# The opening loads in another order, and the folds of w_out moved out of the v stage

### What does this kernel compute?

```python
c_act = silu(c)
shift, scale, gate = split(c_act @ w_ada + b_ada, 3)         # w_ada: 1024 x 3072
h = rms_norm(x, norm_g) * (1 + scale) + shift                # x: 4096 x 1024 for each core
a, a_glu, a_gate, u, v, b_gate = split(h @ w_in, 6)          # w_in: 1024 x 6144
ya = conv31(a * sigmoid(a_glu)) + conv_b                     # depthwise, centred, along the sequence
ya = silu(layer_norm(ya)) * silu(a_gate)
yb = u * (w_s @ layer_norm(v) + b_s) * silu(b_gate)          # w_s: per head, chunks of 128 positions
out = rms_norm(x + gate * (concat(ya, yb) @ w_out), final_g) # w_out: 2048 x 1024
```

### What does the change do?

w_ada is loaded and summed in 16 half-width pieces (six buffers) instead of 8 full-width ones, the shift half first. The casting loads of wa wait for ten of these pieces instead of for the statistics of four tiles of x; x tiles 4 and 5 are loaded once the first GLU unit is done; x, the transposes and the casting loads run one half block less ahead, and other tables two half blocks later. In the second pass the folds go from q = 2 of the v stage and c = 2 of the u stage to c = 4 and c = 6 of the u stage. v and the convolution get fixed PSUM banks in the v stage, and the ring goes on from bank 2 behind it. In the third pass two blocks of gates are computed ahead instead of one, and each later block of gates behind the output tiles.

```diff
-        self.at[key] = [(b, self.fills[b]) for b in range(self.p, self.p + k)]
-        for m, b in enumerate(range(self.p, self.p + k)):
+        self.use(key, self.p, k)
+        self.p += k
+
+    def use(self, key, first, k=1):
+        self.at[key] = [(b, self.fills[b]) for b in range(first, first + k)]
+        for m, b in enumerate(range(first, first + k)):
             self.fills[b] += 1
             self.history[b].append((key, m))
-        self.p += k
...
     P.take(("xt", 0), 2)
-    P.take(("xt", 1), 2)
     P.take(("mod",))
     for hb in range(NHALF):
         for n in range(4 * hb, 4 * hb + 4):
             P.take(("z", n), 2)
-            if n == 4 * hb + 1 and hb + 2 < NHALF:
-                P.take(("xt", hb + 2), 2)
-        if hb == 4:
+            if n == 4 * hb + (hb > 0) and hb + 1 < NHALF:
+                P.take(("xt", hb + 1), 2)
+        if hb == 6:
             P.take(("colsum",), 2)
-        if hb == 10:
+        if hb == 12:
             P.take(("gatebc",), 2)
     for i in range(NB):
         for q in range(4):
-            P.take(("v", i, q), 2)
+            P.use(("v", i, q), (0, 2, 4, 0)[q], 2)
             for k in conv_at[("v", i, q)]:
-                P.take(("cv", k))
+                P.use(("cv", k), 6 + k % 2)
+        P.p = 2
         for c in range(8):
             if c:
                 P.take(("sp", i, c - 1))
@@ -133,15 +136,20 @@
             for k in conv_at[("u", i, c)]:
                 P.take(("cv", k))
         P.take(("sp", i, 7))
-    for i in range(-1, NB):
+    for i in range(2):
+        for c in range(8):
+            P.take(("gate", i, c))
+    for hh in range(2):
+        P.take(("tr", hh), 2)
+    for i in range(NB):
         if i + 1 < NB:
-            for c in range(8):
-                P.take(("gate", i + 1, c))
             for hh in range(2):
                 P.take(("tr", 2 * (i + 1) + hh), 2)
-        if i >= 0:
-            for q in range(4):
-                P.take(("out", i, q), 2)
+        for q in range(4):
+            P.take(("out", i, q), 2)
+        if i + 2 < NB:
+            for c in range(8):
+                P.take(("gate", i + 2, c))
...
-        ada = put("ada", [128, 3, 2 * D], F32, WB0)
+        ada = put("ada", [128, 6, D], F32, WB0)
...
-            def load_ada(j):
-                if j >= 3:
-                    sp.wait_ge(s_acc, j - 2)
-                sp.dma_start(out=ada[:, j % 3, :], in_=wada_r[:, j, 0:2 * D]).then_inc(ld_ada[j % 3], 16)
+            def load_ada(n):
+
+                h, j = divmod(n, KD)
+                if n >= 6:
+                    sp.wait_ge(s_acc, n - 5)
+                sp.dma_start(out=ada[:, n % 6, :], in_=wada_r[:, j, h * D:(h + 1) * D]).then_inc(ld_ada[n % 6], 16)
...
+            load_ada(3)
             load_x(1)
-            load_ada(3)
+            for n in range(4, 2 * KD):
+                load_ada(n)
             load_x(2)
-            load_ada(4)
             load_x(3)
-            load_ada(5)
-            load_ada(6)
-            load_ada(7)
+            sp.wait_ge(*filled(("z", 0)))
             load_x(4)
             load_x(5)
-            load_x(6)
-            load_x(7)
 
             for hb in range(NHALF + 1):
...
-                if hb + 4 < NHALF:
-                    load_x(2 * (hb + 4))
-                    load_x(2 * (hb + 4) + 1)
-                if hb % 2 == 0 and hb < NHALF:
+                if hb + 3 < NHALF:
+                    load_x(2 * (hb + 3))
+                    load_x(2 * (hb + 3) + 1)
+                if hb % 2 == 1:
                     store_hT(hb // 2)
                 if hb == 1:
...
+                if hb == 4:
                     sp.dma_start(out=taps_f[:], in_=taps_d.ap()).then_inc(ld_taps, 16)
                     sp.dma_start(out=bgrow[:], in_=row(bgate_d)).then_inc(ld_bg, 16)
                     load_adag(0)
                     load_adag(1)
-                if 4 <= hb < 10:
-                    load_adag(hb - 2)
-                if hb == 5:
+                if 6 <= hb < 12:
+                    load_adag(hb - 4)
...
-            for t in range(4):
+            for t in range(2):
                 x_rstd(t)
+            po.wait_ge(s_acc, 10)
             for u in range(2):
                 for s in range(2):
                     cast(wa[:, s, :, :], s, ld_wa[s][u], 0, KD, 512 * u, 512 * u + 512)
-            for t in range(4, 6):
+            for t in range(2, 4):
                 x_rstd(t)
             for hb in range(NHALF):
-                if hb + 3 < NHALF:
-                    for t in range(2 * (hb + 3), 2 * (hb + 3) + 2):
+                if hb + 2 < NHALF:
+                    for t in range(2 * (hb + 2), 2 * (hb + 2) + 2):
                         x_rstd(t)
                 if hb == 0:
                     po.wait_ge(s_gs, 1)
-                if hb in (1, 2):
-                    cast(wb[:, 1, :, :], 4, ld_wv, 4 * (hb - 1), 4 * hb)
-                if hb in (3, 4):
-                    cast(wb[:, 0, :, :], 3, ld_wu, 4 * (hb - 3), 4 * (hb - 2))
-                if hb in (5, 6):
-                    cast(wb[:, 2, :, :], 5, ld_wb, 4 * (hb - 5), 4 * (hb - 4))
-                if hb in (8, 9):
-                    cast(wg, 2, ld_wg, 4 * (hb - 8), 4 * (hb - 7))
+                if hb in (2, 3):
+                    cast(wb[:, 1, :, :], 4, ld_wv, 4 * (hb - 2), 4 * (hb - 1))
+                if hb in (4, 5):
+                    cast(wb[:, 0, :, :], 3, ld_wu, 4 * (hb - 4), 4 * (hb - 3))
+                if hb in (6, 7):
+                    cast(wb[:, 2, :, :], 5, ld_wb, 4 * (hb - 6), 4 * (hb - 5))
+                if hb in (9, 10):
+                    cast(wg, 2, ld_wg, 4 * (hb - 9), 4 * (hb - 8))
...
-            transposes(1)
             b, = claim(("mod",))
             pe.wait_ge(s_const, 1)
-            pe.wait_ge(s_acc, KD)
             for e in range(2 * KD):
+                if e % KD == 0:
+                    pe.wait_ge(s_acc, KD + e)
...
-                    if n == 4 * hb + 1 and hb + 2 < NHALF:
-                        transposes(hb + 2)
-                if hb == 4:
+                    if n == 4 * hb + (hb > 0) and hb + 1 < NHALF:
+                        transposes(hb + 1)
...
-            for i in range(-1, NB):
+            for i in range(2):
+                gates(i)
+            for hh in range(2):
+                c_transposes(hh)
+            for i in range(NB):
                 if i + 1 < NB:
-                    n = NB + i + 1
-                    pe.wait_ge(ld_hT[n % 2], 16 * (n // 2 + 1))
-                    for c in range(8):
-                        fm(("gate", i + 1, c), wg, n, c)
                     for hh in range(2):
                         c_transposes(2 * (i + 1) + hh)
-                if i >= 0:
-                    for q in range(4):
-                        out_tile(i, q)
+                for q in range(4):
+                    out_tile(i, q)
+                if i + 2 < NB:
+                    gates(i + 2)
...
-                if hb + 3 < NHALF:
-                    x_sq(2 * (hb + 3))
-                    x_sq(2 * (hb + 3) + 1)
                 tanh(4 * hb)
+                if hb == 0:
+                    hT_evac(1)
                 tanh(4 * hb + 1)
-                if hb + 2 < NHALF:
-                    hT_evac(hb + 2)
+                if 1 <= hb < NHALF - 1:
+                    hT_evac(hb + 1)
                 tanh(4 * hb + 2)
                 tanh(4 * hb + 3)
-                if hb == 3:
+                if hb + 2 < NHALF:
+                    x_sq(2 * (hb + 2))
+                    x_sq(2 * (hb + 2) + 1)
...
-                    if q == 2:
-                        fold(2 * i)
...
-                    if c == 2:
-                        fold(2 * i + 1)
+                    if c in (4, 6):
+                        fold(2 * i + (c - 4) // 2)
```

More of the change, by code:

```diff
@@ L236, in build_program @@
             sem("ld_" + n) for n in ("c", "vecs", "taps", "wsT", "bs", "cb", "fg", "bgate"))
-        ld_ada = [sem(f"ld_ada{k}") for k in range(3)]
+        ld_ada = [sem(f"ld_ada{k}") for k in range(6)]
         ld_adag = [sem(f"ld_adag{k}") for k in range(2)]
@@ L429, in sync_prog @@
                     sp.dma_start(out=G_d.ap()[HALF + S:GROWS, :], in_=zero[0:tail, :]).then_inc(st_zero[1], 16)
+                if hb == 3:
                     sp.dma_start(out=wsT_f[:], in_=wsT_d.ap()).then_inc(ld_wsT, 16)
                     sp.dma_start(out=bsrow[:], in_=row(bs_d)).then_inc(ld_bs, 16)
-                if hb == 2:
+                if hb == 4:
                     sp.dma_start(out=taps_f[:], in_=taps_d.ap()).then_inc(ld_taps, 16)
@@ L436, in sync_prog @@
                     load_adag(1)
-                if 4 <= hb < 10:
-                    load_adag(hb - 2)
-                if hb == 5:
+                if 6 <= hb < 12:
+                    load_adag(hb - 4)
+                if hb == 7:
                     sp.wait_ge(s_taps, 1)
@@ L443, in sync_prog @@
                     sp.dma_start(out=fgmat[:], in_=row(fg_d)).then_inc(ld_fg, 16)
```

(88 more changed lines are left out.)

### Where does the old version spend its time?

The page is one execution under the profiler, slowest core; times in us unless marked ns, Lnnn a source line. Parts: engine busy times, 40 slices in busy tenths (PEclk is TensorE's granted clock), DMA queues, the critical chain, the costliest instruction groups (busy, mean ns, idle before and its releaser), DMA issues.

```text
span 1185.7 us, 17242 instructions; the slowest of 8 cores (1167.4 to 1185.7 us)
## 1 busy us (share of the span) xinstructions
PE 1048.0 (88%) x5928; PEld 536.2 (45%) x5928; DVE 537.0 (45%) x1022; ACT 324.6 (27%) x579; POOL 109.0 (9%) x185
## 2 busy tenths in 40 slices
PE   0467898999969899897979897989899999999996
PEld 0323344444435545454545454554444444444442
DVE  4411453543235454454545453646554464464343
ACT  1223343443121111111111111112624334324411
POOL 1100111100000000000000000000111111121111
PEclk9989898999989989898989898989999999999999
DMA  8987899964273756555555647263624634634432
GB/s 274 244 195 168 205 193 236 256 185 183 103 173 103 212 141 164 163 154 148 148 165 149 183 130 201 106 180 99 239 87 162 220 136 160 226 130 157 163 124 89
DMA packets 126332, 200.26 MB, mean 169 GB/s; under 512 B 81270, under 2 KB 85366, under 8 KB 118056
## 3 DMA queue, kind: packets, MB, share of 16 engines
q1 hardware_dynamic: 113256, 169.80, 46.8%
q0 software_dynamic: 12992, 29.36, 11.0%
HBM read 160.99 MB, written 50.74 MB: 179 GB/s over the span
## 4 chain that ended last, share of the span: by engine, by line
PE 69%; DMA 16%; SPq 7%; DVE 3%; issue 3%; ACT 1%; another core or an unknown queue 1%; POOL 0%; DVEq 0%; POOLq 0%; ACTq 0%
PE ps L643 29%; PE ps L682 19%; PE ps L619 15%; DMA sb_wstg<-w_out 7%; SPq L344 4%; DMA glu_scratch<-sb_Gt 4%; PE ps L635 3%; DMA sb_wa<-w_in 2%; DMA sb_ada<-w_ada 2%; PE ps L662 1%; PE ps L652 1%; PE ps L605 1%; SPq L360 1%; ACT sb_vhat L830 1%
## 5 line engine op out<-in xcount | busy, mean ns | idle before, releaser
L643 PE MATMUL ps<-sb_hT,sb_wb 128*128 128x512 bf16 x1024 | 250.3, 401 | 38.4 <-ACT sb_vhat L830 38.4
L619 PE MATMUL ps<-sb_wa,sb_hT 128*128 128x512 bf16 x1024 | 233.0, 389 | 32.6 <-DVE sb_Gt L912 15.7
L643 PEld LDWEIGHTS ps<-sb_hT,sb_wb 128*128 128x128 bf16 x1024 | 101.9, 102 | 159.7 <-issue 64.4
L619 PEld LDWEIGHTS ps<-sb_wa,sb_hT 128*128 128x128 bf16 x1024 | 101.4, 100 | 158.0 <-issue 47.0
L682 PE MATMUL ps<-sb_wout,sb_sga 128*128 128x512 bf16 x512 | 122.7, 383 | 0.0
L912 DVE SCALAR_TENSOR_TENSOR sb_Gt<-sb_th,ps 128x512 bf16<-128x512 bf16 x64 | 43.7, 687 | 173.5 <-ACT sb_th L783 141.0
L682 PE MATMUL ps<-sb_wout,sb_ybt 128*128 128x512 bf16 x512 | 121.4, 380 | 0.0
L725 PE MATMUL ps<-sb_wb,sb_hT 128*128 128x512 bf16 x512 | 115.6, 379 | 0.0
L643 PE MATMUL ps<-sb_hT,sb_wg 128*128 128x512 bf16 x512 | 111.8, 379 | 0.0
L1069 DVE TENSOR_TENSOR sb_ub<-ps,sb_sgb 128x512 bf16<-128x512 f32 x64 | 44.3, 692 | 137.5 <-ACT sb_sgb L838 137.5
L838 ACT ACTIVATE sb_sgb<-ps 128x512 bf16<-128x512 f32 x64 | 38.3, 598 | 227.6 <-PE ps L643 227.6
(11 more groups left out here) (69 smaller groups left out, 856.6 us busy)
## 6 DMA issues: line engine op xcount, KB each, us to landing
sb_T<-taps_scratch SPq DMA_DIRECT2D x32, 1024.0 KB, 8.2
sb_xt<-x SPq DMA_DIRECT2D x32, 512.0 KB, 10.4
sb_hT<-hT_scratch SPq DMA_DIRECT2D x16, 1024.0 KB, 10.9
sb_xres<-x SPq DMA_DIRECT2D x32, 512.0 KB, 3.5
out<-sb_xres POOLq DMA_DIRECT2D x32, 512.0 KB, 3.0
sb_Gw<-glu_scratch SPq DMA_DIRECT2D x8, 1344.0 KB, 14.4
conv_scratch<-sb_Gw SPq DMA_DIRECT2D x8, 1029.0 KB
sb_ada<-w_ada SPq DMA_DIRECT2D x8, 1024.0 KB, 10.9
```

The costliest lines, as they stand in the source:

```text
L619: mm = pe.matmul(ps[:, bs[s], :], lhsT=hT[:, (t // 4) % 2, j, (t % 4) * 128:(t % 4) * 128 + 128], rhs=wa[:, s, j, 512 * u:512 * u + 512], ...
L643: mm = pe.matmul(ps[:, b, :], lhsT=w[:, j, c * 128:(c + 1) * 128], rhs=hT[:, n % 2, j, :], start=(j == 0), stop=(j == KD - 1))
```

### How long did it take before?

| | before |
|---|---|
| median of 3 runs | 1185.63 us |
| profiled execution, its time | 1187.25 us |
| its span (slowest core; cores 1167.4 to 1185.7) | 1185.7 us |
| TensorE busy | 1048.0 us (88%) |
| VectorE busy | 537.0 us (45%) |
| ScalarE busy | 324.6 us (27%) |
| DMA, mean over the span | 169 GB/s |
| TensorE waits, 0 to 200 us, for wa from w_in | 14.0 us |
| TensorE waits, whole span, for cn of VectorE (L662) | 5.1 us |
| first matmul of the GLU stage | at 57.37 us |
| 57.37 to 120 us: share of time TensorE is busy, 60 to 75, 75 to 90, 90 to 120 us | 93%, 34%, 70% |
| 200 to 320 us | TensorE 100% busy, DMA 193 GB/s |

### What did the forecast say?

TensorE was taken to bound the kernel; 1185.6 - 55 (second pass) - 24 (opening) - 5 (third pass) gave about 1101, set at 1106 us for contention in the GLU stage; range 1084 to 1132, chance of faster 0.94.

### What happened to the run time?

Change in run time: -3.7%.

The changed kernel takes 1143.34 us (median of 4 runs, 1140.78 to 1145.32) against 1185.91 us for the kernel before (now 4 runs, 1185.13 to 1190.62): a ratio of 0.9632, 95% interval 0.9600 to 0.9664. That is 42.6 us less, where 80 were forecast and 1084 us was the low end and 1132 us the high end of the range. The profiled execution took 1140.78 us, with a span of 1139.2 us on its slowest core.

A forecast was written before the change was run, and what follows sets the result against it.

The forecast's parts named there:

- The mechanism in the second pass: Second pass: VectorE's fold at q = 2 waits for w_out, making TensorE wait for vhat; each block loses about 8.7 us.
- the new PSUM order: Second pass: v(i+1, 0) takes bank 1 and waits until VectorE has read it, about 2 us in each of seven blocks.
- the 55 forecast: Second pass: six blocks gain about 6.7 us each, the first about 11, the last some 4.
- The step on the third pass: Third pass: the change saves the 5.1 us wait for cn.
- The term of the opening: First pass: first GLU matmul some 8 us earlier, perhaps half of wa waits and 75-120 us idle time gone; 24 us.
- contention in the GLU stage: GLU stage: may keep part of the gain, so the forecast is 1106 us instead of about 1101.
- The strongest way forecast to a slower kernel: First pass: x lands late beside casting loads, 16 half blocks pay some 6 us each; 1200 us; slower has chance 0.03.
- clock losses behind the new pauses: Worst case only: the new bank waits bring clock losses, which with late x eat all gains, giving 1200 us.

### Why was the prediction wrong in size and right in its main cause?

**The main cause of the outcome is the fold.** With the two folds of a block moved to the u stage and nothing else changed, the kernel took 1119.46 us against 1190.26 us before in the same set of runs, and TensorE's 52.8 us of waits for vhat in the profile before were gone. The whole change reaches only 1143.34 us against 1185.91, because its other parts together cost more than they bring. Against the run with the folds alone, the marks give 18.5 us more in the second pass, 13.8 more at the start of the third and 10.8 less in the first: 21.5 us more, where the median times differ by 23.9. No run joins the folds with only those other parts that helped.

**The mechanism in the second pass was read rightly.** The prediction said that VectorE, in order, sat in the fold waiting for w_out, that TensorE therefore waited for vhat once in each block, and that the pause cost another 2.7 us of slower matmuls. Both the wait and the slower matmuls are gone after the change: 16 matmuls at the start of u take 3.46 us instead of 6.19. It also said that the new PSUM order would cost about 2 us in seven blocks; the trace has 13.0 us in seven waits, the longest 1.9. From the slowest core of the one profile to that of the other, the second pass went from 494.7 to 441.7 us, 53 us against the 55 forecast; as a median over the cores the gain is 49.7, because other cores had lost less to the folds (TensorE waited 41.5 to 53.3 us for vhat by core). The gain without the new banks was sized right as well: the forecast's terms make 55 + 7 x 2 = 69 us, and with the folds moved alone the second pass was 68.2 us shorter. Not forecast were 3.5 us of waits for the two fixed banks of the convolution in the last block. By the run with the folds alone the second pass could have been 18.5 us shorter still: 16.5 us of these are the waits for tt (the last spatial product being read) and for the convolution's banks, which that run, with the old banks, does not have. No run puts back the old banks alone, so this share is read from the waits.

**The step on the third pass failed.** The prediction said, without a reason, that "the third pass saves the 5.1 us wait for cn", the normalised chunks of the convolution. TensorE's order hardly changed there: the kernel before also computed two blocks of gates ahead of the first output tile, and only the first transposes moved behind both. But ScalarE now evaluates both blocks of gates before the first activation of the convolution, VectorE's gated products wait for that, and the statistics of the next four chunks stand behind these products in VectorE's program. The waits for cn grew from 5.1 to 17.5 us, and the way from the first gate to the first matmul with w_out from 37.1 to 50.9 us. With the statistics set ahead of the gated products, and nothing else, it was 37.7 us and the kernel took 1129.47 us. So this term was -5 forecast and +13.8 measured, 19 us of the error.

**The term of the opening was mis-sized.** The step was "the first GLU matmul some 8 us earlier", plus half of the waits for wa and of the idle time between 75 and 120 us, 24 us together. That sum counts some 10 us twice, as the longest wait for wa, 11.03 us up to 84.95, lies in that idle time too; without this it is about 19. The first part came nearly as said: the first GLU matmul came at 44.61 instead of 51.15 us, 6.5 us earlier (the 57.37 us in the table before is not the first GLU matmul). By the end of the last wait for wa the changed kernel was 84.95 - 70.41 = 14.5 us ahead, and at the 177th GLU matmul 123.02 - 98.08 = 24.9 us, as much as forecast (all on the slowest core of either execution). Then it gave most of that back: between 120 and 215 us the DMA engines were busy 0.99 of the time, the stores of G on the chain that ended last took 20 to 28 us each, and TensorE had waits of 20.1 us for Gt (VectorE's gated result, held up by the stores of it) still ahead of it, where the kernel before had 3.6 left; over the whole first pass these waits came to 21.7 us instead of 15.7. The gain at the first matmul of v was 9.0 us, and with the old first pass put back the kernel took 1152.56 us, 9.2 more (6.2 by the ratios).

An earlier start met the full DMA engines sooner. What filled the engines were the casting loads of weights that are needed only from 315 us on, six of them issued between 106 and 193 us: with these moved six half blocks later (the gate weights five) the DMA share in that stretch fell to 0.72, the kernel took 1129.87 us and v started at 298.7 us, 16.2 earlier and 25.2 ahead of the kernel before; 9.9 us of that went again in the second pass, partly in a new wait for the first load of Gw (3.4 to 7.0 us by core). Issuing the stores of G first brought little (1139.01 us): it moved VectorE's waits from the stores (36.0 us to none) to the gate columns of w_ada (8.3 to 37.4 us), and v started at 314.9 us as without that edit. The forecast had named contention in the GLU stage and allowed 5 us for it; the shortfall of this term was 15.

The sum thus: 55 + 24 + 5 forecast, 49.7 + 9.0 - 13.8 = 44.9 measured at the marks, and 42.6 in the median times. The strongest way forecast to a slower kernel, x landing late in every half block, did not come: TensorE's waits for xs all lie ahead of 25 us.

### What carries over to other kernels?

An instruction that waits for a transfer in an in-order engine delays everything behind it, so place it where the load has long landed, and before adding other parts to such a change run that one edit alone: here it was worth 70.8 us, more than the 42.6 of the whole. When TensorE's order is changed, follow the programs of the other engines to the instruction that TensorE needs next, since what stands ahead of it there may now wait longer. In a stretch where the DMA engines are full, changing the order within one queue may, as here, only move the wait to whatever comes last; take out, or move, the transfers that nobody needs yet.

### What did the runs show of the hardware?

A wait was not always paid in clock. The start of v in the second block of the changed kernel (timeline):

```profile
374.93 5.30 PE L740 MATMUL ps<-sb_wb,sb_hT 128*128 128x512 bf16 x16 [1.71 <-DVE sb_tt L955]
```

After this pause of 1.71 us the 16 matmuls took 5.30 us, at a granted clock of 0.68; after each of six pauses of 1.89 us in the later blocks they took 3.61, at 1.00, and units without a pause took 3.63. The pause of 5.97 us in the kernel before was followed by 8 matmuls in 3.57 us, 446 ns each, at a granted clock of 0.50, where 16 undisturbed ones take 3.46 us, 216 ns each: the lower and the higher of the two levels of the clock, 1.2 and 2.4 GHz. The forecast had clock losses behind the new pauses only in its worst case; between 400 and 500 us the granted clock is 1.00 in the changed kernel and was 0.93 before. The Trainium skill, "TensorE: Matmul & The Clock Gate", Part 1, says that the lower level is the default and activity releases the higher one; the traces agree in that the lower level followed the pause of 5.97 us, and do not tell why the shorter pause of 1.71 us cost clock and the six of 1.89 us did not.

SyncE's transfers were slowed by those that GpSimd had issued: the store of 256 KB issued at 181.78 us took 28.29 us, with casting loads issued at 176.91 and 193.33 us (the six took 18.2 to 23.6 us to land). The stores of G issued between 120 and 215 us took 21.8 us to land in the median, 20.9 with the stores first in SyncE's queue, and 12.1 with the casting loads moved later. The Trainium skill, "DMA: Bandwidth & Descriptors", section on SWDGE vs HWDGE vs iDMA, says that the two kinds of queue feed different internal queues of each DMA engine, which takes turns between them. The two runs agree with that, though they do not look inside the DMA engines: with the stores first v still started at 314.9 us, with the casting loads moved at 298.7.
